# Retention's weighted values: one full-precision product replaced by three products of high and low parts

## What was changed

The values leave PSUM as a float32r high part (ScalarE) and a low part that VectorE subtracts from the same bank, into the MLPs' activation buffer `spl[1]`; the bank is given back by VectorE's subtraction and no longer by ScalarE's copy. The decayed scores get a high part in the rotation's buffer (ScalarE) and a low part in place (VectorE). The weighted values are then three float32r products per pair of tiles. VectorE's low part of value chunk 8 is placed at `c == 0` of its loop, behind `weights.ahead(slots[k + "w", 0])`.

```diff
--- before.py
+++ after.py
@@ -370,7 +370,9 @@
         stat = sb("stat", 1024)
         posi, posf = trig[:, 0, :].bitcast(I32), trig[:, 1, :]
         prows = trig[:, 2:4, :].rearrange("p a s -> p (a s)").rearrange("p (l a n) -> p l a n", l=DEPTH, a=2)
+        arena_at = -(-nc.sbuf_base // 32) * 32
         arena = sb("arena", 17408)
+        rounded = nc.alloc_sbuf_tensor_at("rounded", [P, 17408], F32R, offset=arena_at)
         bank = [ctx.enter_context(nc.psum_tensor(f"bank{r}", [P, 512], F32)) for r in range(NSUM)]
         acc = ctx.enter_context(nc.psum_tensor("acc", [P, TT, D], F32))
         bank += [acc[:, tt, h * 512:(h + 1) * 512] for tt in range(TT) for h in range(HALVES)]
@@ -424,6 +426,8 @@
         rv = area(6144, TT, 2048)
         rg = area(10240, TT, 2048)
         rsd = area(14336, RH, MAP)
+        rds = [rounded[:, at:at + RH * MAP].rearrange("p (h n) -> p h n", n=MAP) for at in (4096, 14336)]
+        rvs = [a.rearrange("p (t n) -> p t n", n=2048) for a in (rounded[:, 6144:10240], spl[1][:, :])]
         rsum = [area(10240 + 1024 * i, 2, 512) for i in range(2)]
         rin = [area(12288 + 512 * i, 2, S) for i in range(2)]
 
@@ -475,7 +479,7 @@
         slot_free = [sem(f"slot_free{r}") for r in range(NSLOT)]
         bank_full = [sem(f"bank_full{r}") for r in range(NBANK)]
         bank_read = [sem(f"bank_read{r}") for r in range(NBANK)]
-        names = ("rot_summed rot_ready ident_loaded loaded gain_loaded pos_loaded x_loaded0 x_loaded1 rows_loaded grows_loaded tok_loaded zeroed angles_ready softplus_in softplus_exp lam_in lam_exp "
+        names = ("rv_hi rsd_ready rsd_hi rsd_lo rot_summed rot_ready ident_loaded loaded gain_loaded pos_loaded x_loaded0 x_loaded1 rows_loaded grows_loaded tok_loaded zeroed angles_ready softplus_in softplus_exp lam_in lam_exp "
                  "x_squared var_ready std_ready xn_ready qk_squared qk_var qk_std c_scaled roped_ab roped_c "
                  "scores_max probs probs_scaled diff_ready yc_var yc_std yc_ready branches_added merge_added merged acc_full x_ready x_halves "
                  "conv_scaled conv_done silu_done hid_ready hid_used relu_done rot_out gn_var gn_std ro_gated "
@@ -1181,10 +1185,14 @@
                     transposes(banks[k + "t", i], ro, 2 * i)
 
                 for h in range(RH):
-                    in_sbuf(k + "s", [h])
+                    wait(V["rsd_lo"], 4 * n + h + 1)
                     for tt in range(TT):
                         o, end = open_bank(banks[k + "o", 2 * h + tt])
-                        weighted(o[:, :], rsd[:, h, :], lambda kt: rv[:, kt, h * RDV:(h + 1) * RDV], tt, end)
+                        for kt in range(tt + 1):
+                            c = (tt + kt) * P
+                            product(o[:, :], lambda i: rds[i][:, h, c:c + P],
+                                    lambda i: rvs[i][:, kt, h * RDV:(h + 1) * RDV], kt == 0, kt == tt,
+                                    end if kt == tt else None)
                     if h == 3:
                         for i in range(2):
                             turned(i)
@@ -1736,7 +1744,9 @@
                 k = f"r{n}"
                 def values(c):
                     for tt in range(TT):
-                        copies(k + "w", (c, tt), rv[:, tt:tt + 1, (c - 8) * 256:(c - 6) * 256])
+                        u = banks[k + "w", (c, tt)]
+                        full(act, u)
+                        A(rvs[0][:, tt, (c - 8) * 256:(c - 6) * 256], bank[u.r][:, :], ACT.Copy).then_inc(V["rv_hi"], 1)
 
                 for c in (8, 9):
                     weights.ahead(slots[k + "w", c])
@@ -1766,6 +1776,9 @@
                                  scale=parg[:, G_RET + 16 * n + f:G_RET + 16 * n + f + 1])
                     last.then_inc(V["hi_out"], 1)
 
+                for h in range(RH):
+                    act.wait_ge(V["rsd_ready"], 4 * n + h + 1)
+                    A(rds[0][:, h, :], rsd[:, h, :], ACT.Copy).then_inc(V["rsd_hi"], 1)
                 for h in range(RH):
                     weights.ahead(slots[k + "w", 16 + 2 * h])
                     act.wait_ge(V["gn_var"], 4 * n + h + 1)
@@ -2514,19 +2527,46 @@
                     T(parg[:, :], bank[u.r][:, 0:G_ALL]).then_inc(bank_read[u.r], 1)
                     d()
                     dve.wait_ge(V["trig_ready"], 1)
+                def low_values(c):
+
+                    for tt in range(TT):
+                        u = banks[k + "w", (c, tt)]
+                        cs = slice((c - 8) * 256, (c - 6) * 256)
+                        dve.wait_ge(V["rv_hi"], 8 * n + c - 8 + tt + 1)
+                        TTO(rvs[1][:, tt, cs], bank[u.r][:, :], f32(rvs[0][:, tt, cs]), ALU.subtract)\
+                            .then_inc(bank_read[u.r], 1)
+
                 for c in range(8):
                     weights.ahead(slots[k + "w", c])
+                    if c == 0:
+                        low_values(8)
                     rotated(c, 8 * n + c, cosr, sinr, n0, n0 + c)
                 for c in range(10, 16):
                     weights.ahead(slots[k + "w", c])
                     if n == 0 and c == 10:
                         softplus()
+                    if c % 2:
+                        low_values(c - 1)
                 dve.wait_ge(V["tab_full"], tabs[k + "decay", 0].fills)
-                for h in range(RH):
+
+                def decayed(h):
+
                     b = banks[k + "s", h]
                     full(dve, b)
                     TTO(rsd[:, h, :], bank[b.r][:, 0:MAP], tab[:, h * MAP:(h + 1) * MAP], ALU.mult)\
                         .then_inc(bank_read[b.r], 1)
+                    dve.drain().then_inc(V["rsd_ready"], 1)
+
+                def low_decayed(h):
+
+                    dve.wait_ge(V["rsd_hi"], 4 * n + h + 1)
+                    TTO(rds[1][:, h, :], rsd[:, h, :], f32(rds[0][:, h, :]), ALU.subtract).then_inc(V["rsd_lo"], 1)
+
+                decayed(0)
+                for h in range(1, RH):
+                    decayed(h)
+                    low_decayed(h - 1)
+                low_decayed(3)
                 dve.drain().then_inc(V["tab_free"], 1)
                 def low(i):
```

## The computation

```python
q, k, v, g = jnp.split(x @ w_in, [H * dk, 2 * H * dk, 2 * H * dk + H * dv], axis=-1)
q = rope(q.reshape(B, S, H, dk), positions)
k = rope(k.reshape(B, S, H, dk), positions) * (dk ** -0.5)
...
s = jnp.einsum('bhid,bhjd->bhij', qi, ki) * intra_decay
inner = jnp.einsum('bhij,bhjv->bhiv', s, vi)
...
y = ((out - mu) * lax.rsqrt(var + GN_EPS)).reshape(B, S, H * dv) * gn_g
y = jax.nn.silu(g) * y
return y @ w_o
```

## Where the time went without the edit

| | |
|---|---|
| time, median of 3 runs | 2083.84 us (2083.83 to 2084.2) |
| the profiled execution: its own time, its span | 2085.47 us, 2083.7 us |
| granted TensorE clock, mean | 0.997 of full speed |
| TensorE matmul busy | 2050.8 us, 98% |
| VectorE busy | 1528.6 us, 73% |
| ScalarE busy | 1052.6 us, 51% |
| DMA queue with the weights | 54.6% of the 16 engines, 374.90 MB |
| chain that ended last | TensorE 87%, VectorE 6%, ScalarE 2% |

### One profiled run, no edit

How to read it: one execution, slowest core, us unless ns; L and a number is a source line. 1 busy time by engine, 2 the same in 40 slices (tenths; PEclk the granted TensorE clock), 3 DMA queues, 4 the chain that set the end, 5 groups by cost and what they waited for, 6 DMA issues and landing times.

```text
span 2083.7 us, 27288 instructions
## 1 busy us (share of the span) xinstructions
PE 2050.8 (98%) x11335; PEld 1768.6 (85%) x11335; DVE 1528.6 (73%) x1677; ACT 1052.6 (51%) x1232; POOL 158.7 (8%) x94
## 2 busy tenths in 40 slices
PE   7999999999999999999999999999999999999998
PEld 6998888899978888878888988888888888778887
DVE  5878799787979777665766797666876667566665
ACT  4564555556556545454534575344653445455432
POOL 2001011030101204100000000000000005000000
PEclk9999999999999999999999999999999999999999
DMA  7544555564445555545655646654456556455662
GB/s 257 173 141 158 166 197 197 166 216 139 148 158 198 184 188 189 182 167 173 214 196 182 207 155 200 211 188 144 159 184 218 185 183 209 148 182 182 206 197 101
DMA packets 244724, 377.68 MB, mean 181 GB/s; under 512 B 14085, under 2 KB 179194, under 8 KB 244602
## 3 DMA queue, kind: packets, MB, share of 16 engines
q1 hardware_dynamic: 244314, 374.90, 54.6%
q10 hardware_dynamic: 288, 1.05, 0.1%
HBM read 374.87 MB, written 1.05 MB: 180 GB/s over the span
## 4 chain that ended last, share of the span: by engine, by line
PE 87%; DVE 6%; ACT 2%; DVEq 2%; DMA 1%; issue 0%; SPq 0%; ACTq 0%
PE bank L730 44%; PE acc L730 41%; DVE slot_lo L1955 3%; DVEq L1950 2%; PE bank L728 2%; ACT slot_hi L1460 1%; DMA slot<-in_w_in 1%; PE acc L728 0%; DVE arena L2029 0%; DVE arena L2186 0%; DVE arena L2642 0%; SPq L592 0%; DVE arena L2299 0%; DVE arena L2338 0%; ACT arena L1455 0%
## 5 line engine op out<-in xcount | busy, mean ns | idle before, releaser
L1955 DVE TENSOR_TENSOR slot_lo<-slot,slot_hi 128x2048 fp32r<-128x2048 f32 (+1 forms) x344 | 794.1, 2315 | 285.6 <-ACT slot_hi L1460 284.7
L1460 ACT ACTIVATE slot_hi<-slot 128x2048 fp32r<-128x2048 f32 (+1 forms) x344 | 652.1, 1904 | 386.7 <-DMA slot<-in_mlp_w 313.0
L730 PE MATMUL acc<-slot_hi,split 128*128 128x512 f32 (+1 forms) x2236 | 703.3, 389 | 2.9 <-DVE split L2653 1.5
L730 PE MATMUL bank<-split,slot_hi 128*128 128x512 f32 (+1 forms) x2524 | 575.3, 357 | 7.2 <-DVE arena L2328 6.9
L730 PEld LDWEIGHTS bank<-split,slot_hi 128*128 128x128 f32 x2524 | 439.6, 190 | 66.6 <-issue 8.6
L730 PEld LDWEIGHTS acc<-slot_hi,split 128*128 128x128 f32 x2236 | 418.1, 188 | 88.4 <-DVE split L2282 1.9
L730 PE MATMUL acc<-slot_lo,split 128*128 128x512 f32 (+1 forms) x1118 | 432.7, 387 | 0.0
L730 PE MATMUL bank<-split,slot_lo 128*128 128x256 f32 x2094 | 354.7, 283 | 0.0
L730 PEld LDWEIGHTS bank<-split,slot_lo 128*128 128x128 f32 x2094 | 310.7, 191 | 16.5
L730 PEld LDWEIGHTS acc<-slot_lo,split 128*128 128x128 f32 x1118 | 210.4, 188 | 39.7 <-issue 1.0
L730 PE MATMUL bank<-slot_hi,split 128*128 128x512 f32 (+1 forms) x804 | 227.7, 391 | 3.4 <-ACT split L1478 2.6
(11 more groups left out here) (230 smaller groups left out, 1476.0 us busy)
## 6 DMA issues: line engine op xcount, KB each, us to landing
slot<-in_mlp_w SPq DMA_DIRECT2D x128, 1024.0 KB, 5.3
slot<-in_ret_w_in SPq DMA_DIRECT2D x48, 1024.0 KB, 5.2
slot<-in_w_up SPq DMA_DIRECT2D x40, 1024.0 KB, 5.1
slot<-in_w_in SPq DMA_DIRECT2D x38, 1024.0 KB, 5.3
slot<-in_w_down SPq DMA_DIRECT2D x22, 1024.0 KB, 4.9
slot<-in_ret_w_o SPq DMA_DIRECT2D x16, 1024.0 KB, 4.8
slot<-in_lru_w_in SPq DMA_DIRECT2D x10, 1024.0 KB, 5.3
slot<-in_w_out SPq DMA_DIRECT2D x8, 1024.0 KB, 4.8
```

The source lines that it names most:

```text
L730: i = nc.tensor.matmul(o, w, m, start=start, stop=stop)
L1460: A(whi[u.r][:, 0:u.cols], raw[u.r][:, 0:u.cols], ACT.Copy).then_inc(slot_hi[u.r], 1)
L1955: TTO(wlo[u.r][:, 0:u.cols], raw[u.r][:, 0:u.cols], f32(whi[u.r][:, 0:u.cols]), ALU.subtract)\
```

## Expected

TensorE was taken to bound both retentions, its matmuls almost without a gap. Waits of 7.4 and 2.9 us less a 4.2 us gain made +6.1 us, 2089.9 us, range 2087 to 2093.

## Measured

The kernel needs nearly the same time, 0.47% more.

| | before | after |
|---|---|---|
| time, median (4 runs each) | 2083.84 us (2083.82 to 2084.2) | 2094.44 us (2093.73 to 2095.01) |
| ratio to before | 1 | 1.0047, 95% interval 1.0034 to 1.006 |
| profiled execution, its span | 2083.7 us | 2091.9 us |
| granted TensorE clock, mean | 0.997 | 0.994 |

The change makes the kernel slower by 10.6 us of median, and by 8.2 us of span between the two profiled executions. In the later runs the kernel before took 2085.36 and 2085.22 us (medians of 19 runs each, 2083.39 to 2086.68 us); 2094.44 us is 9.1 to 9.2 us above those. The two profiled executions are no exact measure of the change: the changed one is already 0.55 us ahead when the first retention's chunk 0 begins (789.92 against 790.47 us), before anything that was changed.

A forecast was written before the change was run, and what follows sets the result against it.

The forecast's parts named there:

- which banks, which wait, which retention: Chunk 8's banks: TensorE reopens bank 0 at 1711.42 in the second retention, bank 2 with chunk 1 in the first.
- 7.4 us and 2.9 us of new waiting: TensorE waits for VectorE to free chunk 8's banks: about 7.4 us in the second retention, 2.9 us in the first.
- the parts of the scores: Score parts are made while later heads' scores are still on TensorE, and should cost no wait.
- nothing gives the waits back: After chunk 8's waits in both retentions, TensorE has no idle time to absorb them; 7.4 and 2.9 us stay.
- a wait costs its length: On TensorE in both retentions every new wait counts in full: 7.4 + 2.9 us.
- the gain: Weighted values: three float32r products take 0.68 us instead of 0.86 us; 24 x 0.18 = 4.2 us off the path.

## Looking back

### Why the prediction was right in its direction and wrong in its size

**The main cause.** The kernel became 10.6 us slower (2083.84 to 2094.44 us) because the two PSUM banks of the first value chunk (chunk 8) are given back by a VectorE subtraction that stands in VectorE's program order behind the low part of a weight slot, and that slot must first be loaded and rounded. TensorE stands still for 7.56 us in the second retention and 2.57 us in the first, and works at half clock behind the longer wait. The late release put into the kernel before by itself, with no product changed, made it 12.5 us slower (2097.88 against 2085.36 us); the change with all its products, but with the banks given back by ScalarE after a copy, was 3.7 us faster (ratio 0.9982, 0.9973 to 0.9991).

**Right: which banks, which wait, which retention.** The prediction read from the plan that TensorE reopens chunk 8's first bank at once in the second retention and its second bank with chunk 1 in the first. It forecast 7.4 us and 2.9 us of new waiting; the trace shows 7.56 us (0.28 us of which was there before) and 2.57 us, each released by the subtraction it named. No other bank is waited for on account of the value subtractions, and no wait for the parts of the scores appears, as it said.

**Right: nothing gives the waits back.** The forecast held that TensorE has no idle time to absorb a wait. With the late release alone, waits of 7.3 (new) and 2.7 us and 2.2 us at half clock make 12.2 us, and 12.5 us was measured. With the two subtractions of the change moved ahead of the slot's low part, the second wait was 3.5 us, the first was gone, and the kernel took 2086.53 us.

**Wrong: a wait costs its length.** The sum 7.4 + 2.9 - 4.2 = +6.1 us gave 2089.9 us, with a range up to 2093; 2094.44 us was measured. It priced the waits as if TensorE went on at full speed behind them, so it put the time at half clock at nothing. After the 7.56 us wait the granted clock is at its lower level, 1.2 GHz (a mean of 0.57 over 1719 to 1726 us, against 1.00 before), and from the start of the first group of matmuls behind the wait to that of the third it took 5.26 us where it had taken 2.87 us. This missing term is 2.4 us, the largest single error of the sum. The Trainium skill says in "TensorE: Matmul & The Clock Gate", Part 1, "The HAM clock gate", that the array runs at half rate by default and after idleness, and that only activity brings back the full rate. By that rule a loss behind the long wait was to be expected, and the trace agrees; behind the 2.57 us wait there was none (1.91 us for the first group of eight).

**Slightly wrong: the gain.** The prediction had 24 products at 0.18 us, 4.2 us. A product went from 0.86 to 0.695 us, so 24 x 0.165 = 4.0 us. In each retention TensorE then waits 0.5 us more ahead of the last transposes, where VectorE gives back a bank (1.2 us in place of 0.7), a term that the sum did not have; it leaves about 3.0 us by the traces. With the waits taken out, 3.7 us was measured, with an interval of 1.9 to 5.6 us that holds both. The Trainium skill says in "FP8 and Floating Point Precision", "TensorE Precision Notes", that true FP32 takes four passes through the array, high and low with each other. The trace agrees roughly in size: 0.86 us is 3.7 times the 0.23 us of one float32r matmul of the same shape.

**What the sum should have been.** 7.3 + 2.6 + 2.4 - 3.0 = +9.3 us. Of the 3.2 us by which this is more than the predicted +6.1 us, 2.4 us is the half clock and 1.2 us the smaller gain, less 0.4 us for waits that came out slightly shorter. In two later sets of 19 runs the kernel before had medians of 2085.36 and 2085.22 us, and 2094.44 us is 9.1 to 9.2 us above those. Against the four runs that stood beside it (2083.84 us) it is 10.6 us. The remaining 1.4 us lies in the kernel before, whose 38 later runs took 2083.4 to 2086.7 us, and not in the change: the late release alone, less the 3.7 us of gain, makes 2097.88 - 3.7 = 2094.2 us in the later runs, which is the changed kernel's time. The two profiled executions differ by 8.2 us in span: 0.55 us of the rest lies before the first retention, and 0.4 us behind the last matmul (7.67 us to the end in place of 8.05).

That the spread of the kernel before comes from the clock after waits that it has with or without the change is likely. Two waits of 3.4 us, at 232 and 611 us, were followed by half clock in six traced executions and not in a seventh, which makes 3.1 to 4.3 us between executions. The mean granted clock on record leans the same way: 11 of the 38 runs at 0.998 took 2084.9 us on average, the 23 at 0.997 took 2085.4 us. Where the clock fell is known only for the profiled executions, so it stays open how much of the spread this explains.

### What to carry to other kernels

When a PSUM bank's release moves from one engine to another, price it by where the new last reader stands in its engine's program order, and not by its duration: 0.65 us of subtraction cost a 7.6 us wait because it stood behind a weight slot still to be loaded. Look in the bank plan for which later use opens that bank first; the same code cost 9.7 us in one retention and 3.2 us in the other. When a tensor-bound kernel gets a new wait of some microseconds, add the time at half clock behind it (here 2.2 to 2.5 us behind 7.6 us, 1.5 us behind 3.5 us, nothing behind 2.6 us). A copy that frees the bank at once, with the parts made from the copy, kept the gain. Changes of some microseconds need many runs of both kernels: four runs of the kernel before lay within 0.4 us of each other and still 1.4 us under its later medians.

### What the runs showed of the hardware that was not expected

Behind a short wait the clock stayed up, and behind a longer one its price did not follow the length of the wait. The waits of 2.6 to 2.7 us were followed by full speed in all three traced executions that have one. Behind the waits of 7.5 to 7.6 us, 2.2 to 2.5 us were lost up to the fourth group of matmuls in the three that have one, with 3.56, 3.55 and 3.55 us for the first group of eight matmuls. Behind the waits of 3.4 us, which every kernel here has at 232 and at 611 us, six traced executions lost between 1.4 and 2.8 us each time by the same measure, as much as behind 7.6 us, and the seventh lost nothing at either (1.92 us for eight matmuls at 611 us, against 3.29 us in the profiled execution of the kernel before). A wait of 3.5 us was followed by 1.5 us of loss.

While TensorE's clock was at half, the other engines kept their durations: in the changed kernel VectorE took 2.29 us for a slot's low part at 1716 us, the same as in the kernel before.
